# Routing, ranks and one-hot slot rows computed tile by tile inside the attention loop, gates and spill table moved behind the slot table

**Trace summary.** The page is one execution under the profiler, slowest core; times in us unless marked ns, Lnnn a source line. Parts: engine busy times, 40 slices in busy tenths (PEclk is TensorE's granted clock), DMA queues, the critical chain, the costliest instruction groups (busy, mean ns, idle before and its releaser), DMA issues.

```text
span 1862.3 us, 42589 instructions
## 1 busy us (share of the span) xinstructions
PE 1701.3 (91%) x18800; PEld 1207.5 (65%) x18800; DVE 775.0 (42%) x1400; ACT 326.7 (18%) x590; POOL 174.0 (9%) x223
## 2 busy tenths in 40 slices
PE   7999999999998599999999997299999999999970
PEld 5454444999897244568788874277777777777750
DVE  3846766566665810110122112643233333332216
ACT  3124334121122220211222222000000000000002
POOL 3000000131311400000000000130000000000003
PEclk9999999899998899999999999599999999999995
DMA  5433110232133131623000012489999999999937
GB/s 197 157 119 130 34 38 17 64 76 61 26 76 128 55 136 34 204 83 101 12 12 23 12 52 107 164 283 390 394 398 387 391 389 391 396 404 396 390 137 271
DMA packets 92134, 332.15 MB, mean 178 GB/s; under 512 B 15766, under 2 KB 38412, under 8 KB 83180
## 3 DMA queue, kind: packets, MB, share of 16 engines
q1 hardware_dynamic: 78732, 279.03, 40.5%
q0 software_dynamic: 9600, 38.57, 6.1%
q10 hardware_dynamic: 3696, 12.98, 1.8%
HBM read 284.65 MB, written 40.66 MB: 175 GB/s over the span
## 4 chain that ended last, share of the span: by engine, by line
PE 87%; DVE 7%; issue 2%; DMA 1%; ACT 1%; DVEq 1%; POOL 1%; SPq 0%; POOLq 0%; ACTq 0%
PE bank L1122 19%; PE bank L710 13%; PE bank L1143 12%; PE bank L1030 6%; PE bank L1094 6%; PE bank L990 6%; PE bank L928 2%; DVE arena L1488 2%; PE bank L939 2%; PE bank L1086 2%; PE bank L1008 2%; PE bank L1058 1%; PE bank L1016 1%; PE bank L936 1%; PE bank L870 1%
## 5 line engine op out<-in xcount | busy, mean ns | idle before, releaser
L1122 PEld LDWEIGHTS bank<-arena 128*64 128x64 f32 x8448 | 353.8, 138 | 48.7 <-issue 33.7
L1122 PE MATMUL bank<-arena 128*64 128x96 f32 x8448 | 360.3, 248 | 23.0 <-DVE arena L1976 21.9
L710 PE MATMUL bank<-arena 128*128 128x512 f32 x576 | 249.8, 593 | 2.6 <-DVE arena L1483 1.8
L1143 PE MATMUL bank<-arena 128*96 128x512 f32 x528 | 234.5, 597 | 1.5 <-DVE arena L1985 1.5
L710 PEld LDWEIGHTS bank<-arena 128*128 128x128 f32 x576 | 108.8, 190 | 140.1 <-issue 140.1
L1976 DVE STREAM_TRANSPOSE arena<-arena 32x256 f32<-32x256 f32 x396 | 172.0, 434 | 6.2 <-issue 1.2
L1143 PEld LDWEIGHTS bank<-arena 128*96 128x96 f32 x528 | 83.4, 163 | 128.5 <-issue 123.0
L1030 PE MATMUL bank<-arena 128*128 128x128 f32 x1024 | 119.5, 276 | 1.0 <-DVE arena L1809 1.0
L1030 PEld LDWEIGHTS bank<-arena 128*128 128x128 f32 x1024 | 117.1, 192 | 2.1 <-issue 1.8
L1990 DVE COPY arena<-bank 96x512 f32<-96x512 f32 x33 | 22.7, 687 | 220.3 <-PE bank L1143 220.3
L1094 PE MATMUL bank<-arena 128*128 128x512 f32 x256 | 111.3, 593 | 1.2 <-ACT arena L1384 1.2
(11 more groups left out here) (312 smaller groups left out, 1948.3 us busy)
## 6 DMA issues: line engine op xcount, KB each, us to landing
arena<-in_w_exp_gate SPq DMA_DIRECT2D x33, 2048.0 KB, 18.7
arena<-in_w_exp_up SPq DMA_DIRECT2D x33, 2048.0 KB, 18.5
arena<-in_w_exp_down SPq DMA_DIRECT2D x33, 2048.0 KB, 17.9
d_y<-arena ACTq DMA_DIRECT2D x33, 384.0 KB, 9.2
arena<-in_w_in_tiles SPq DMA_DIRECT2D x18, 512.0 KB, 3.6
d_y<-arena POOLq DMA_DIRECT2D x1, 8064.0 KB, 37.2
arena<-in_x SPq DMA_DIRECT2D x4, 1024.0 KB, 8.7
arena<-in_w_mix_out SPq DMA_DIRECT2D x2, 2048.0 KB, 8.5
```

The costliest lines, as they stand in the source:

```text
L710: m = pe.matmul(banks[2 * s + h][:, :], wring[s][:, k, :], hT[:, k, 512 * h:512 * h + 512], start=(k == 0), stop=(k == KT - 1))
L1122: m = pe.matmul(bank[h:h + 64, f * CAP:(f + 1) * CAP], w[:, k, f * P + h:f * P + h + 64], xbT[s][:, k, :], start=(k == 0), stop=(k == KT - 1))
L1143: m = pe.matmul(banks[5 + h][0:CAP, :], hidT[:, k, :], WD[s][:, k, 512 * h:512 * h + 512], start=(k == 0), stop=(k == 3))
```

**Starting point.**

| what | value |
|---|---|
| median of three runs | 1868.89 us |
| the profiled execution | 1864.21 us, span 1862.3 us |
| TensorE busy | 1701.3 us, 91% of the span |
| VectorE busy | 775.0 us, 42% |
| slice of attention, 1089.00 to 1128.50 | TensorE busy 39.50 of 39.50 us, VectorE 8.11 |
| stretch 1160 to 1211, behind the attention | TensorE busy 13.09 of 51 us, granted clock 0.57 |
| a small VectorE instruction of the routing | 0.17 to 0.23 us, next start about 0.26 us on |
| idle of VectorE before the first residual add of a tile | 13.90 us |
| ScalarE's table load before the square root of the last tile | 1.28 us |
| gather of an expert's 96 rows, issue to landing, median | 10.2 us |

**Computes.**

```python
def hierarchical_moe(h, w_rg, b_rg, w_re, b_re, w_gate, w_up, w_down):
    hf = h.reshape(-1, D_MODEL)                                   # 1024 x 1024
    logits1 = hf @ w_rg + b_rg                                    # 4 groups
    grp = jnp.argmax(logits1, axis=-1)
    g1 = jnp.take_along_axis(jax.nn.softmax(logits1, axis=-1), grp[:, None], axis=-1)
    logits2 = jnp.einsum('nd,gde->nge', hf, w_re) + b_re          # 8 experts a group
    logits2 = jnp.take_along_axis(logits2, grp[:, None, None], axis=1)[:, 0]
    top_v, top_i = lax.top_k(logits2, 2)
    gates = g1 * jax.nn.softmax(top_v, axis=-1)
    eid = grp[:, None] * 8 + top_i
    ...   # the tokens of each expert are collected in blocks
    def run_block(args):                                          # one block, one expert
        tok, gate, e = args
        xb = hf[tok]
        hid = jax.nn.silu(xb @ w_gate[e]) * (xb @ w_up[e])        # 1024 -> 512
        return (hid @ w_down[e]) * gate[:, None]                  # 512 -> 1024
    ...   # and the block rows are added back to their tokens
```

**Patch.** Routing of tile t-1 and the slot rows of tile t-2 are computed by VectorE inside the attention pass of tile t, and TensorE takes the ranks of tile i-1 behind the logits of tile i. The index matmuls of tiles 0 to 5 run between the attention and the last tile's norm. The buffers of the routing move to other places (OH, MT and constants into what is later expert 0's down weight, so that load now waits until the index table is read). Behind the index table come slots, then the turn of expert 0's rows, then the spill block list, then expert 1's turn, then the gates. ScalarE does a one-element square root ahead of the last tile's norm. The finding of the first maximum takes three instructions in place of five.

```diff
...
@@ -429,13 +433,18 @@
 
-            pool.wait_ge(sem("x_attn"), 4 + 2 * TT)
-            for v, pat, base in ((io32, [[1, NE]], 0), (io4b, [[1, NG]], 8), (io8b, [[1, EPG]], 16), (io_base, [[CAP, NE]], 0),
-                                 (ioM, [[CAP, MORE]], CAP), (ioO, [[1, OVER]], 0), (io_cap, [[1, CAP]], 0)):
-                step(pool.iota(v, pat, base=base, channel_multiplier=0, allow_small_or_imprecise_dtypes=True))
-            step(pool.iota(tokid, [[P, TT]], base=0, channel_multiplier=1))
+            def iotas(views):
+                for v, pat, base in views:
+                    step(pool.iota(v, pat, base=base, channel_multiplier=0, allow_small_or_imprecise_dtypes=True))
+
+            pool.wait_ge(sem("v_ps"), 4)
+            iotas(((neg32, [[1, NE]], -9 * 64), (neg4, [[1, NG]], -64), (neg8, [[1, EPG]], -64), (io_cap, [[1, CAP]], 0)))
             step(pool.iota(tokf, [[P, TT]], base=0, channel_multiplier=1, allow_small_or_imprecise_dtypes=True))
             pool.sem_inc(*reach("router_consts"))
+            pool.wait_ge(sem("x_attn"), 4 + 2 * TT)
+            iotas(((io_base, [[CAP, NE]], 0), (ioM, [[CAP, MORE]], CAP), (ioO, [[1, OVER]], 0)))
+            step(pool.iota(tokid, [[P, TT]], base=0, channel_multiplier=1))
+            pool.sem_inc(*reach("slot_consts"))
             pool.wait_ge(sem("xn_stored1"), 16 + 64)
...
@@ -627,13 +636,14 @@
                     load_up(0, 0)
-                    load_down(0, 0)
                 sp.wait_ge(sem("xn_ready"), i + 1)
                 sp.dma_start(d_xn[i * P:(i + 1) * P, :], xs[i % 2].rearrange("p k d -> p (k d)")).then_inc(sem("xn_stored0") if i % 2 == 0 else sem("xn_stored1"), 16)
             sp.wait_ge(sem("x_attn"), 4 + 2 * TT)
             load_gate(1, 1)
             load_up(1, 1)
             load_down(1, 1)
+            sp.wait_ge(*reached("table_read"))
+            load_down(0, 0)
             load_gate(0, 2, 2)
...
@@ -1042,12 +1052,28 @@
 
+            def ranks(i, bank, c, m=None):
+
+                pe.wait_ge(*reached(f"marks_ready{i}"))
+                pe.matmul(bank[:, c:c + NE], strictU[:, :], MS[:, i, :], start=True, stop=False)
+                return pe.matmul(bank[:, c:c + NE], ones[:, :], MA[:, i, :], start=False, stop=True)
+
+            def index(tiles, first, last):
+
+                for i in tiles:
+                    for a in range(2):
+                        m = pe.matmul(banks[0][0:CAP, 0:NE], OH[:, 8 * a + i, :], MT[:, 8 * a + i, :],
+                                      start=(first and i == tiles[0] and a == 0), stop=(last and i == tiles[-1] and a == 1))
+                return m
+
             def rows_logits(i):
 
                 pe.wait_ge(sem("router_loaded"), 128)
                 pe.wait_ge(sem("hT_ready"), 4 + 2 * (18 + i + 1))
                 for k in range(KT):
                     m = pe.matmul(banks[6][:, 0:36], hB[:, k, i * P:(i + 1) * P], wrt[:, k, :], start=(k == 0), stop=(k == KT - 1))
+                if i > 0:
+                    m = ranks(i - 1, banks[6], 64)
                 m.then_inc(sem("lg_ps"), 1)
...
@@ -1094,22 +1120,20 @@
 
+            pe.wait_ge(*reached("consts_b"))
             queries(0, range(KT))
             pe.wait_ge(sem("wqvo_loaded"), 64)
             for t in range(TT):
                 attend(t, t % 2, t == TT - 1)
+            pe.wait_ge(*reached("onehot_ready5"))
+            index(range(0, 6), True, False)
             rows_norm(TT - 1)
             rows_logits(TT - 1)
-            pe.wait_ge(*reached("marks_ready"))
-            pe.wait_ge(*reached("consts_b"))
-            pe.matmul(banks[1][:, 0:256], strictU[:, :], MS.rearrange("p i e -> p (i e)"), start=True, stop=False)
-            pe.matmul(banks[1][:, 0:256], ones[:, :], MA.rearrange("p i e -> p (i e)"), start=False, stop=True)
-            pe.matmul(banks[1][:, 256:288], ones[:, :], c32[0], start=True, stop=True).then_inc(*reach("ranks_ps"))
-
+            ranks(TT - 1, banks[1], 0)
+            pe.matmul(banks[1][:, 32:64], ones[:, :], MS[:, TT - 1, :], start=True, stop=False)
+            pe.matmul(banks[1][:, 32:64], ones[:, :], MA[:, TT - 1, :], start=False, stop=True).then_inc(*reach("ranks_ps"))
             pe.wait_ge(*reached("onehot_ready"))
-            for k in range(2 * TT):
-                m = pe.matmul(banks[0][0:CAP, 0:NE], OH[:, k, :], MT[:, k, :], start=(k == 0), stop=(k == 2 * TT - 1))
-            m.then_inc(*reach("index_ps"))
+            index(range(6, 8), False, True).then_inc(*reach("index_ps"))
 
...
@@ -1389,9 +1413,10 @@
                 attend_act(t, t % 2, t == TT - 1)
+            act.activation(small[:, 61:62], eps_col, ACT.Sqrt)
             rows_act(TT - 1)
-            act.wait_ge(*reached("l1_ready"))
-            act.activation(e8[0][:, :, 0:NG], e8[0][:, :, 0:NG], ACT.Exp).then_inc(*reach("exp_l1"))
+            act.wait_ge(*reached("dv_ready"))
+            act.activation(E0, E0, ACT.Exp).then_inc(*reach("exp_l1"))
             act.wait_ge(*reached("dv_ready"))
...
@@ -1837,7 +1862,60 @@
                 dve.wait_ge(sem("router_loaded"), 128)
+                if i > 0:
+                    dve.tensor_copy(RKE[:, i - 1, :], banks[6][:, 64:96])
                 dve.tensor_tensor(LG[:, i, :], banks[6][:, 0:36], brt, ALU.add).then_inc(sem("lg_ready"), 1)
+                dve.drain()
+
+            def red(o, a, op):
+                dve.tensor_reduce(o, a, AX_X, op)
+                dve.drain()
+
+            grp, m1, s1, i0, v0, i1, v1 = s8[0], s8[1], s8[2], s8[3], s8[4], s8[5], s8[7]
+
+            def route(i):
+
+                at = lambda v: v[:, i:i + 1]
+
+                def first_of_max(o, best, a, neg, t):
+                    red(best, a, ALU.max)
+                    dve.scalar_tensor_tensor(t, a, best, neg, ALU.is_equal, ALU.mult)
+                    dve.drain()
+                    red(o, t, ALU.min)
+
+                first_of_max(at(grp), at(m1), LG[:, i, 0:NG], neg4, t4)
+                dve.tensor_scalar(E0[:, i, :], LG[:, i, 0:NG], at(m1), None, ALU.subtract)
+                tsc(t4, neg4, at(grp), None, ALU.is_equal)
+                tt(l2.rearrange("p (g e) -> p g e", g=NG), LG[:, i, NG:36].rearrange("p (g e) -> p g e", g=NG),
+                   t4.rearrange("p (g o) -> p g o", o=1).to_broadcast((P, NG, EPG)), ALU.mult)
+                red(e2, l2.rearrange("p (g e) -> p e g", g=NG), ALU.add)
+                first_of_max(at(i0), at(v0), e2, neg8, t8)
+                tsc(t8, neg8, at(i0), -3.0e38, ALU.is_equal, ALU.mult)
+                tt(e2, e2, t8, ALU.add)
+                first_of_max(at(i1), at(v1), e2, neg8, t8)
+                for v in (i0, i1):
+                    dve.tensor_scalar(at(v), at(grp), float(EPG), at(v), ALU.mult, ALU.add)
+                if i == 0:
+                    dve.memset(MA[:, 0, :], 0.0)
+                else:
+                    dve.tensor_tensor(MA[:, i, :], MA[:, i - 1, :], MS[:, i - 1, :], ALU.add)
+                dve.drain()
+                for a, v in enumerate((i0, i1)):
+                    dve.tensor_scalar(O2[a][:, i, :], neg32, at(v), None, ALU.is_equal)
+                dve.drain()
+                dve.tensor_tensor(MS[:, i, :], O2[0][:, i, :], O2[1][:, i, :], ALU.add).then_inc(*reach(f"marks_ready{i}"))
+                for a in range(2):
+                    dve.tensor_scalar(MT[:, 8 * a + i, :], O2[a][:, i, :], tokf[:, i:i + 1], None, ALU.mult)
+                dve.drain()
+
+            def onehot(i):
+
+                for a in range(2):
+                    tt(t32, RKE[:, i, :], O2[a][:, i, :], ALU.mult)
+                    red(s8[11 + a][:, i:i + 1], t32, ALU.add)
+                    m = dve.tensor_scalar(OH[:, 8 * a + i, :], io_cap, s8[11 + a][:, i:i + 1], None, ALU.is_equal)
+                if i == 5:
+                    m.then_inc(*reach("onehot_ready5"))
 
...
@@ -1853,6 +1931,9 @@
                     rows_evac(t - 1)
+                    if t > 1:
+                        onehot(t - 2)
+                    route(t - 1)
                 for h in range(2):
...
@@ -1860,79 +1941,35 @@
             dve.sem_inc(sem("xn_stored1"), 16)
+            dve.wait_ge(*reached("router_consts"))
             for t in range(TT):
                 attend_dve(t, t % 2)
             rows_diag(TT - 1)
             rows_store(TT - 1)
             rows_evac(TT - 1)
             dve.drain()
-            dve.wait_ge(*reached("router_consts"))
             b3 = lambda v, n: v.rearrange("p (o e) -> p o e", o=1).to_broadcast((P, TT, n))
             c3 = lambda v, n: v.rearrange("p (i o) -> p i o", o=1).to_broadcast((P, TT, n))
-            l1 = LG[:, :, 0:NG]
-
-            def red(o, a, op):
-                dve.tensor_reduce(o, a, AX_X, op)
-                dve.drain()
-
-            def first_of_max(o, best, a, n, iob, t):
-
-                red(best, a, ALU.max)
-                tt(t, a, c3(best, n), ALU.is_equal)
-                tsc(t, t, -2.0 * EPG, None, ALU.mult)
```

(121 more changed lines are left out.)

**After the run.** Faster: a run takes 0.66% less time than it did.

| kernel | median us | ratio to before (95% interval) |
|---|---|---|
| before, in the runs beside the change | 1870.27 | |
| the change | 1856.32 (1853.61 to 1860.56) | 0.9934 (0.9915 to 0.9953) |
| the change, a second time | 1855.31 (1853.23 to 1859.50) | 0.9926 (0.9910 to 0.9943) |

The kernel is faster by 0.66% (0.47 to 0.85), or 12.3 us of 1870; the two medians of the table differ by 14.0 us, since the ratio is an estimate of its own and not their quotient. The forecast was 1855.0 in 1849 to 1861. The profiled execution of the change took 1856.94 us, its span is 1855.3 us.

A forecast was written before the change was run, and what follows sets the result against it. TensorE was taken to bound the attention and expert loops, and to idle ahead of the experts while VectorE works. Terms -15.2 - 1 - 1.3 - 1 + 4.2 = -14.3 us gave 1855.0 us, range 1849 to 1861.

The forecast's parts named there:

- Main cause: Last logits to index table: one tile's routing and short remainders left, 10.8 us in place of 26.0, a gain of 15.2.
- The price in the attention loop: Attention tiles: four short matmul instructions each at 0.117 us, 2.8 us over six tiles; VectorE's added 6.5 us a tile fits idle time.
- two waits of the last tile and its tail: Attention's last tile: the added matmul instructions and the copy delay two waits, costing 1.4 us.
- The square root's table ahead of time: Last tile's norm: the square root's table, loaded ahead, saves 1.3 us.
- Turn of the first expert's rows: Behind the index table: turn waits for slots (6.7 us) or gather meeting weight loads (8 to 9), formerly 9.4; gain 1.
- The expert loop shifts whole: Expert loop: triggered by TensorE's own progress, it should shift whole, though its DMA share is 1.01.
- Faster clock at the last tile's norm: Ahead of the experts: a TensorE kept busy by the early index matmuls saves about 1 us.

**Why the prediction was right, and which of its steps missed.**

The time lay in the range, and the direction and the main cause were right. One step had the wrong sign, one gain came in only one of four traces, and a cost in the attention's last tile was not in the sum. That the total still came out near the forecast is in part luck.

- **Main cause, right.** The gain comes from routing that no longer stands between the last logits and the index table: VectorE's batch work lies in its waits inside the attention tiles, 24 of the 32 index matmuls in TensorE's wait ahead of the last tile's norm, and what is left takes 11.0 us where it took 26.0. The forecast was 10.8. The new order behind the attention (gates and spill block list moved back), put alone into the kernel of before, brought a ratio of 0.9980 and a way of 24.5 us; the whole change brought 0.9926 on the same chip. So of the 15.0 us saved on this way the order's part is 1.5, and of the whole gain the order is worth some 4 us and the rest of the change on balance some 10.
- **The price in the attention loop, right for the instructions, with a cost beside it that had no term.** TensorE never pauses in the full tiles of the loop (40.00 of 40.00 us busy), so additions there cost in full. The four rank instructions cost 0.44 us a tile; the forecast had 0.117 us each, 0.47 a tile. VectorE's added work, 6.5 us by forecast and 5.3 busy in a tile of the trace, cost nothing there, because it lies in time that VectorE spent waiting for the output projection. From the first to the last residual add the change, traced a second time, took 281.7 us against 278.8 before, 2.9 us more, and the way from the last logits' matmuls to the finished logits was 0.6 us longer: 3.5 us where the forecast had 2.8 for the loop and 1.4 for two waits of the last tile and its tail. But this is the one of four traces with tile-wise routing (two of the change, two of variants that differ from it only behind the attention) in which the last tile's 32 transposes ran at the full clock. In the other three the way to the last residual add was 5.1 to 6.1 us longer than before, and the norm's matmuls and these transposes at the half clock make up what they took beyond the 2.9. Both traces with batch routing have the transposes at the full clock. Whether the change causes this is open.
- **The square root's table ahead of time, right.** From the end of the last tile's square to its root it was 1.35 us before and 0.07 after, with the table load gone from between them. The rows before, then after:

```profile
1161.76 0.19 ACT L1365 ACTIVATION_READ_ACCUMULATOR arena<-arena 128x1 f32 x1
1162.00 1.28 ACT L1367 ACT_TABLE_LOAD   x1
...
1163.30 0.29 ACT L1367 ACTIVATE small<-small 128x1 f32<-128x1 f32 x1
```

```profile
1169.95 0.19 ACT L1389 ACTIVATION_READ_ACCUMULATOR arena<-arena 128x1 f32 x1
1170.21 0.29 ACT L1391 ACTIVATE small<-small 128x1 f32<-128x1 f32 x1
```

  The Trainium skill, "ScalarE: Activation LUTs", section "What ACT_TABLE_LOAD costs", gives about 1283 ns for the load; the trace's 1.28 us agrees, while the drain of about 1380 ns that it adds to every switch does not stand in this 1.35 us stretch.
- **Turn of the first expert's rows, wrong.** The turn is VectorE's transposing of the gathered rows. The step said that it would start when the gather, meeting the weight loads, was there, some 8 to 9 us behind the index table, and so 1 us earlier than before. It started 2.0 us later (11.4 us against 9.4). The term that was mis-sized is the wait for the gather: 1.1 us passed up to its issue, and from issue to the turn it was 10.2 us in both traces of the change. The moved down load did it: with that load held back until the rows had landed, the gather took 4.2 us and the first expert matmul came 12.4 us behind the table, not 16.8. The order's gain in this stretch, 3.0 us in the kernel of before, is thus there, but the down load's new place takes it and more: 4.4 us. With the spill block list back ahead of the turn the first matmul came no later (15.6 us behind the table), since VectorE waits there anyhow. The Trainium skill, "DMA: Bandwidth & Descriptors", section "Issuing engines are not separate DMA queues", says that transfers started by the scalar, sync or GpSimd engine run on the same 16 DMA engines and interleave. The trace agrees: the first two gathers from GpSimd's queue took 4.0 to 4.8 us without a new weight load beside them and 8.9 to 11.1 with one from the sync engine.
- **What made up for it, in part luck.** The sum forecast was -14.3 us, and the two comparisons with before give -12.3 (8.8 to 15.9 faster) and -13.8 (10.6 to 16.8 faster). The traces give less: between that of before and the second of the change the spans differ by 10.6 us, made up of 0.3 for a later start of the attention, 2.9 to its last residual add, -0.7 to the last logits, -15.0 to the index table, 2.0 to the first expert matmul and -0.1 behind it. The traced execution of before (1864.21 us) was 4.1 us faster than the median of the 17 runs beside the change, that of the change (1853.38 us) 1.9 us faster than its own median, and those 17 runs of one kernel range from 1862.53 to 1874.77 us; where the slower ones spend the time no trace shows. The 3 us that the turn missed lie within the intervals, so the medians cannot show them; the distances in the traces do.
- **The expert loop shifts whole, right.** From the first expert matmul to the end of the span it is 651.0 us before, 650.0 and 650.9 in the two traces of the change, although the loop's DMA share is 1.01.
- **Faster clock at the last tile's norm, missed and small.** The forecast gave 1 us to a TensorE kept busy by the early index matmuls. The norm's 16 matmuls took 3.44 us before, with a granted clock of 0.61 from 1164 to 1168; they took 2.05 in the first trace of the change, at 1.00, but 3.44 again in the second and 3.68 in the two other kernels with tile-wise routing. So the gain is not there reliably. From the last residual add to the last logits it was 10.4 us before and 9.2 and 9.7 in the two traces of the change.

**What to carry to other kernels.**

Serial work on a small engine that stands between two TensorE stages is best cut by the tile and put where that engine waits anyway; read from the trace what of it has to follow the last tile, and price only that. Here it took 13.5 us off the way to the index table (24.5 to 11.0) for 0.44 us of TensorE a tile. When a buffer's move makes a load start later, look at what it then runs beside: a 2 MB load of no urgency, issued 0.9 us ahead of a small gather that everything waits for, took back 4.4 us. Before a reorder is credited, see whether the engine waits there for something else. And read more than one trace: here a single pair showed 7.0 us of a gain that the repeated runs put at 12 to 14.

**What the runs showed of the hardware that was not expected.**

- A gather of 96 rows (384 KB) landed in 4.0 to 4.8 us without another load beside it, in 4.2 beside only the last 1.6 us of one, and in 8.9 to 10.2 us (the first gather) when a 2 MB load was issued 0.9 us ahead of it. The load itself landed in 8.8 us when it was issued behind the gather and in 11.5 to 13.5 ahead of it.
- The half clock falls on different instructions in executions of the same kernel: the last tile's 32 transposes took 6.17 us in one and 3.81 in the other, with the granted clock at 0.52 (1148 to 1152) and at 1.00 (1144 to 1148). In both, TensorE had waited 5.1 us for the probabilities 8 to 9 us earlier. The Trainium skill, "TensorE: Matmul & The Clock Gate", Part 1, section "What's actually happening", likewise calls the number of slow matmuls at a kernel's start run-variable; here the difference stands in mid-kernel.
- At a granted clock of 1.00 the 24 early index matmuls (96 columns of weights) took 2.15 us, 0.09 us each. At 0.50 the last 8 took 1.49 us, 0.19 each, and the 32 of the kernel before 5.33 us, 0.17 each.
